# HGRN2 mixer, head by head: projections and gated norm placed inside the scan, tokens kept for the merge, other outputs moved to DRAM meanwhile

### Which function is being tuned?

```python
def _gla_scan(q, k, v, logf, s0):
    '''S_t = diag(f_t) S_{t-1} + k_t v_t^T, o_t = S_t^T q_t with per-channel log forget logf (chunked, exact).'''

def _hgrn2_mixer(q_raw, f_raw, i_raw, gate_raw, s0, lb, norm_w):
    q = q_raw.reshape(B, L, HG_HEADS, HG_DK) * HG_DK ** -0.5
    f = lb + (1.0 - lb) * jax.nn.sigmoid(f_raw.astype(jnp.float32))
    logf = jnp.log(f).reshape(B, L, HG_HEADS, HG_DK)
    k = (1.0 - f).reshape(B, L, HG_HEADS, HG_DK)
    v = i_raw.reshape(B, L, HG_HEADS, HG_DV)
    o, s_new = _gla_scan(q, k, v, logf, s0)
    return _gated_rmsnorm(o, gate_raw, norm_w), s_new

    # in the layer: q_raw, f_raw, i_raw, gate_raw and merge are columns of x @ w_in
    g = jax.nn.sigmoid(merge).reshape(B, L, 3, D)
    m = (g[:, :, 0] * (o_a @ w_branch[0]) + g[:, :, 1] * (o_b @ w_branch[1])
         + g[:, :, 2] * (o_c @ w_branch[2]))
```

### Which lines change?

The projection is no longer a stage of its own. `hgrn2` projects the four tiles of head 0, and then puts the products for the next head's four tiles, in pieces of a third of a tile, behind each level of the current head's scan, and in halves of such pieces between its blocks; weight splits, copies out of PSUM, and the norm and gate of the head before lie between the levels on their engines. The norm of the samples moves into `recurrent_samples`. To make room, the outputs of the other two mixers (4.2 MB) are stored to DRAM at the start, their place serves the scan's buffers, and `merge` loads them back. The split tokens stay on chip through `merge`, which does not load them again. The state update in a block becomes one VectorE operation.

```diff
-def recurrent_samples(c, name, states, o, q, k, vT, decay, beta=None):
+def recurrent_samples(c, name, states, o, q, k, vT, decay, beta=None, norm=None):
...
+            if norm:
+                pe.wait_ge(s["sq"], 1)
+                pe.matmul(ps[:, TURN, 0:NPR], c.ones[:], t[:], start=True, stop=True).then_inc(s["ss"], 1)
...
+            if norm:
+                act.wait_ge(s["ss"], 1)
+                act.activation(w[:], ps[:, TURN, 0:NPR], ACT.Ln, bias=c.eps[:], scale=1.0 / P).then_inc(s["ln"], 1)
+                act.wait_ge(s["ln"], 1)
+                act.activation(w[:], w[:], ACT.Exp, scale=-0.5).then_inc(s["r"], 1)
...
+            if norm is None:
+                dve.tensor_copy(o[:, :, TP:T], ps[:, OUT, 0:NPR].rearrange("p (h b) -> p h b", b=NB))
+            else:
+                weight, gate = norm
+                link(dve.tensor_copy(qc[:], ps[:, OUT, 0:NPR]))
+                dve.tensor_tensor(t[:], qc[:], qc[:], ALU.mult).then_inc(s["sq"], 1)
+                dve.wait_ge(s["r"], 1)
+                link(dve.scalar_tensor_tensor(qc[:], qc[:], weight[:], w[:], ALU.mult, ALU.mult))
...
-def hgrn2(c):
+def hgrn2(c, x):
...
-        z = sb("z", [P, 16, T])
-        with ExitStack() as cx:
-            x = Tokens(c, "hx", lambda n, sh, dt: cx.enter_context(nc.sbuf_tensor(f"hx_{n}", sh, dt)))
-            project(c, "hgp", dr["w_hg"], 16, z, x, z[:, 8:16], H4)
+        z = sb("z", [P, 2, 4, T])
...
+            raw, w2 = s2("raw", [P, 2, KT, P]), s2("w2", [P, 2, 2, KT, P], FR)
...
+            place = lambda k: c.o01[:, k, 0:TP]
+            by_chunk = lambda t: t.rearrange("p (i t) -> p i t", t=BLK)
+            E, Z, qg, kd = (place(0), place(1)), (place(2), place(3)), place(4), place(5)
+            kt, vt = place(6), place(7)
+            norm = kt
...
+            KINDS = (F, Q, V, GATE)
+            NTILES = 4 * H4
+            VT, KTB, PROJ = 2, 4, 6
...
+            def tile(t):
+                return t // 4, KINDS[t % 4]
...
+                sp.dma_start(raw[:, 0], dr["w_hg"][4 * F]).then_inc(s["raw0"], 16)
+                sp.dma_start(raw[:, 1], dr["w_hg"][4 * Q]).then_inc(s["raw1"], 16)
                 sp.dma_start(up[:], dr["squares"]).then_inc(s["in"], 16)
+                sp.dma_start(nw[:], dr["hg_norm"]).then_inc(s["in"], 16)
+                sp.wait_ge(x.s["here3"], 16)
+                sp.dma_start(dr["s_o"], c.o01[:]).then_inc(s["spilled"], 16)
+                for t in range(2, NTILES):
+                    h, kind = tile(t)
+                    sp.wait_ge(s["split"], t - 1)
+                    sp.dma_start(raw[:, t % 2], dr["w_hg"][4 * kind + h]).then_inc(s[f"raw{t % 2}"], 16)
+                sp.wait_ge(s["qg"], H4 - 1)
+                sp.wait_ge(s["gated"], H4 - 1)
+                sp.wait_ge(s["vt"], H4 - 1)
+                sp.wait_ge(s["mm"], (H4 - 1) * NL)
                 states.load(sp)
...
+            @block.gpsimd
+            def _(pool):
+                def split(t):
+                    j = t % 2
+                    pool.wait_ge(s[f"raw{j}"], 16 * (t // 2) + 16)
+                    if t >= 2:
+                        pool.wait_ge(s["projected"], NW * (t - 1))
+                    pool.tensor_copy(w2[:, j, 0], raw[:, j]).then_inc(s["w_high"], 1)
+                    pool.wait_ge(s["w_high"], t + 1)
+                    pool.tensor_tensor(w2[:, j, 1], raw[:, j], w2[:, j, 0], ALU.subtract).then_inc(s["split"], 1)
+
+                def gated(h):
+                    pool.wait_ge(s["normed"], h + 1)
+                    pool.tensor_tensor(o[:, h, 0:TP], o[:, h, 0:TP], z[:, h % 2, GATE, 0:TP], ALU.mult).then_inc(s["gated"], 1)
+
+                for t in range(6):
+                    split(t)
+                pool.wait_ge(s["spilled"], 16)
+                for h in range(H4):
+                    G = Gs[:, h % 2, 0:TP]
+                    pool.wait_ge(s["G"], h + 1)
+                    for l in range(LEV):
+                        n = h * LEV + l
+                        hs = 1 << l
+                        v = lambda t: t.rearrange("p (i u x) -> p i u x", u=2, x=hs)
+                        Gv, Ev = v(G), v(E[n % 2])
+                        anchor = Gv[:, :, 0, hs - 1:hs].to_broadcast([P, TP // (2 * hs), hs])
+                        if n >= 2:
+                            pool.wait_ge(s["Z"], n - 1)
+                        pool.tensor_tensor(Ev[:, :, 1], Gv[:, :, 1], anchor, ALU.subtract)
+                        pool.tensor_tensor(Ev[:, :, 0], anchor, Gv[:, :, 0], ALU.subtract).then_inc(s["D"], 1)
+                        if l == 1:
+                            Gc = by_chunk(G)
+                            if h:
+                                pool.wait_ge(s["ktc"], h)
+                            pool.tensor_tensor(by_chunk(kd), Gc[:, :, BLK - 1:BLK].to_broadcast([P, NBLK, BLK]), Gc, ALU.subtract).then_inc(s["kd0"], 1)
+                            if h and h + 1 < H4:
+                                split(4 * h + 5)
+                        if l == 3 and h + 1 < H4:
+                            split(4 * h + 6)
+                        if l == 4 and h:
+                            gated(h - 1)
+                        if l == 6 and h + 1 < H4:
+                            split(4 * h + 7)
+                            if h + 2 < H4:
+                                split(4 * h + 8)
+                gated(H4 - 1)
+
+            @block.tensor
+            def _(pe):
+                def piece(t, n, part):
+
+                    u = NW * t + n
+                    out = ps[:, PROJ + u % 2, 0:W]
+                    if part == 0:
+                        pe.wait_ge(s["split"], t + 1)
+                        if u >= 2:
+                            pe.wait_ge(s["copied"], u - 1)
+                    for k in range(4 * part, 4 * part + 4):
+                        if u == 0 and k % 2 == 0:
+                            pe.wait_ge(x.s["low"], k // 2 + 1)
+                        mm = product(pe, out, w2[:, t % 2], x, k, third(n), k == 0, k == KT - 1)
+                    if part:
+                        mm.then_inc(s["projected"], 1)
+
+                def whole(t, n):
+                    piece(t, n, 0)
+                    piece(t, n, 1)
+
+                def squares_of(h):
+                    pe.wait_ge(s["sq"], h + 1)
+                    pe.wait_ge(s["oc"], NBLK * (h + 1))
+                    for n in range(2):
+                        mm = pe.matmul(ps[:, KTB + n, :], c.ones[:], norm[:, n * 512:(n + 1) * 512], start=True, stop=True)
+                    mm.then_inc(s["ss"], 1)
+
+                def level(h, l):
...
+                for t in range(4):
+                    for n in range(NW):
+                        whole(t, n)
+                for h in range(H4):
+                    nxt = 4 * (h + 1) if h + 1 < H4 else None
+                    pe.wait_ge(s["k"], h + 1)
+                    pe.wait_ge(s["copied"], NW * (4 * h + 2))
+                    for l in range(-1, LEV):
+                        level(h, l)
+                        if l == 0 and h:
+                            squares_of(h - 1)
+                        if l == 1:
+                            if h:
+                                pe.wait_ge(s["Su"], NBLK * h)
+                            pe.wait_ge(s["copied"], NW * (4 * h + 3))
+                            for i in range(NBLK):
+                                t_ = pe.transpose(ps[:, VT + i // 4, (i % 4) * P:(i % 4 + 1) * P], z[:, h % 2, V, i * BLK:(i + 1) * BLK], c.ident[:])
+                            t_.then_inc(s["vt"], 1)
+                        if nxt:
+                            whole(nxt + (l + 1) // 3, (l + 1) % 3)
+                    pe.wait_ge(s["kd"], h + 1)
+                    if h:
+                        pe.wait_ge(s["ln"], h)
+                    for i in range(NBLK):
+                        t_ = pe.transpose(ps[:, KTB + i // 4, (i % 4) * P:(i % 4 + 1) * P], kd[:, i * BLK:(i + 1) * BLK], c.ident[:])
+                    t_.then_inc(s["turned"], 1)
+                    if nxt:
+                        whole(nxt + 2, 2)
+                    pe.wait_ge(s["ktc"], h + 1)
+                    pe.wait_ge(s["vtc"], h + 1)
+                    pe.wait_ge(s["qg"], h + 1)
+                    pe.wait_ge(s["wide"], h + 1)
+                    pe.wait_ge(s["widest"], h + 1)
+                    for i in range(NBLK):
+                        n = h * NBLK + i
+                        t = slice(i * BLK, (i + 1) * BLK)
+                        if i >= 2:
+                            pe.wait_ge(s["oc"], n - 1)
+                            pe.wait_ge(s["Su"], n - 1)
+                        pe.matmul(ps[:, VT + n % 2, 0:P], by_chunk(kt)[:, i, :], by_chunk(vt)[:, i, :], start=True, stop=True)
+                        if i:
+                            pe.wait_ge(s["Su"], n)
+                        pe.matmul(ps[:, KTB + n % 2, 0:P], S[:, h, :], qg[:, t], start=True, stop=False)
```

(245 more changed lines are left out.)

21 lines of the change are left out of this document (9 added, 12 removed).

### Where does the old version spend its time?

The page is one execution under the profiler, slowest core; times in us unless marked ns, Lnnn a source line. Parts: engine busy times, 40 slices in busy tenths (PEclk is TensorE's granted clock), DMA queues, the critical chain, the costliest instruction groups (busy, mean ns, idle before and its releaser), DMA issues. The chain is left out here.

```text
span 3023.8 us, 41416 instructions
## 1 busy us (share of the span) xinstructions
PE 2556.7 (85%) x16111; PEld 2037.2 (67%) x16111; DVE 1257.7 (42%) x2180; ACT 975.9 (32%) x1342; POOL 713.9 (24%) x545
## 2 busy tenths in 40 slices
PE   8999799969978993995545699999798997999991
PEld 7866456669957992994443688888445535777870
DVE  1032366555236663005673110111242106888876
ACT  1100277632222222014431211111000116777764
POOL 2230155433303334232332111110000250011002
PEclk9999599989957996997556899999997998999995
DMA  4452700021100002110000311110212009999986
GB/s 128 96 168 82 186 1 1 2 107 48 45 28 9 1 1 88 42 42 30 1 1 32 115 42 42 44 50 14 104 71 92 0 0 348 390 390 385 395 323 255
DMA packets 84909, 317.46 MB, mean 105 GB/s; under 512 B 14669, under 2 KB 35933, under 8 KB 64085
## 3 DMA queue, kind: packets, MB, share of 16 engines
q1 hardware_dynamic: 62854, 257.81, 23.8%
q10 hardware_dynamic: 13328, 32.37, 3.2%
q0 software_dynamic: 8608, 25.65, 2.4%
HBM read 281.43 MB, written 38.55 MB: 106 GB/s over the span
## 5 line engine op out<-in xcount | busy, mean ns | idle before, releaser
L2454 DVE TENSOR_TENSOR ex_low<-ex_raw,ex_high 128x2048 fp32r<-128x2048 f32 x138 | 308.8, 2286 | 143.7 <-ACT ex_high L2450 142.9
L2450 ACT ACTIVATE ex_high<-ex_raw 128x2048 fp32r<-128x2048 f32 x138 | 256.3, 1910 | 26.0 <-ACT o L2644 14.6
L172 PE MATMUL ps<-mg_high,mg_wg 128*128 128x344 f32 x576 | 191.4, 332 | 41.3 <-POOL mg_wg L2024 41.3
L174 PE MATMUL ps<-mg_low,mg_wg 128*128 128x344 f32 x576 | 184.7, 321 | 0.0
L173 PE MATMUL ps<-mg_high,mg_wg 128*128 128x344 f32 x576 | 184.6, 320 | 0.0
L1035 POOL TENSOR_SCALAR np_z<-np_z,np_sm 128x640 f32<-128x640 f32 (+12 forms) x128 | 125.4, 1004 | 231.7 <-DVE np_sm L1001 231.7
L2042 PE MATMUL ps<-o,mg_wb 128*128 128x344 f32 x576 | 170.4, 452 | 0.0
L172 PE MATMUL ps<-hx_high,hgp_w 128*128 128x344 f32 x384 | 123.8, 323 | 41.9 <-DVE hx_low L164 41.9
L2465 PE MATMUL ps<-ex_high,ex_xh 128*128 128x512 f32 x368 | 150.1, 408 | 8.3 <-DVE ex_xl L2688 8.3
L2466 PE MATMUL ps<-ex_high,ex_xl 128*128 128x512 f32 x368 | 146.8, 399 | 0.0
L2467 PE MATMUL ps<-ex_low,ex_xh 128*128 128x512 f32 x368 | 146.6, 398 | 0.0
(11 more groups left out here) (526 smaller groups left out, 6025.0 us busy)
## 6 DMA issues: line engine op xcount, KB each, us to landing
ex_raw<-in_w_eg SPq DMA_DIRECT2D x46, 1024.0 KB, 7.2
ex_raw<-in_w_eu SPq DMA_DIRECT2D x46, 1024.0 KB, 9.5
ex_raw<-in_w_ed SPq DMA_DIRECT2D x46, 1024.0 KB, 9.7
mg_raw<-in_w_mg SPq DMA_DIRECT2D x24, 512.0 KB, 3.8
scratch_s_rows<-o ACTq DMA_DIRECT2D x23, 512.0 KB, 8.7
dnp_w<-in_w_dn SPq DMA_DIRECT2D x16, 512.0 KB, 3.6
hgp_w<-in_w_hg SPq DMA_DIRECT2D x16, 512.0 KB, 3.7
ns_pg<-in_cache ACTq DMA_DIRECT2D x32, 192.0 KB, 2.8
```

Of the source, the lines that this page charges most:

```text
L172: pe.matmul(out, w[:, 0, k, :], x.high[:, k, tokens], start=first, stop=False)
L174: return pe.matmul(out, w[:, 0, k, :], x.low[:, k, tokens], start=False, stop=final)
L2450: act.activation(self.high[:, q], self.raw[:, q], ACT.Copy).then_inc(self.high_done[q], 1)
L2454: eng.tensor_tensor(self.low[:, q], self.raw[:, q], self.high[:, q], ALU.subtract).then_inc(self.low_done[q], 1)
```

### How long did it take before?

| | before |
|---|---|
| time, median of 3 runs | 3023.57 us (3020.3 to 3026.98) |
| profiled execution: time / span | 3025.53 / 3023.8 us |
| TensorE matmul busy | 2556.7 us, 85% of the span |
| VectorE busy | 1257.7 us, 42% |
| ScalarE busy | 975.9 us, 32% |
| GpSimd busy | 713.9 us, 24% |

### What did the forecast say?

TensorE bounds the projection; in the scan VectorE bounds the levels and turns between engines the blocks. Terms -137 + 66 - 8 - 7 - 7 = -93 us give 2930 us, range 2902 to 2960.

### What happened to the run time?

The kernel now needs 2.8% less time.

The changed kernel takes 2939.49 us (median of 4 runs, 2934.7 to 2942.75) against 3024.4 us before: a ratio of 0.9719, with a 95% interval of 0.9701 to 0.9738, or 85 us less. The profiled executions are 91 us apart (2932.9 and 3023.8), but 8 of those lie ahead of the changed stage: it starts at 1173.06 us here and at 1181.05 before, and in three more kernels with the same code up to there it started at 1179.86, 1180.46 and 1174.90.

The account below looks back on a forecast made before the run.

Parts of the forecast that it names:

- The projection leaves the path and the decay of head 0 overlaps its last tile: Before the scan: twelve of sixteen tiles leave the path, 137 us; head 0's decay and first differences overlap projection, 8 less.
- Heads 0 to 2 become bound by TensorE: In the scan: pieces of 46 us, own matmuls 16, gaps 9 make 71 instead of 49 us per head; 66 back.
- The clock comes up to near its full level: In the scan: TensorE, nearly always busy, runs a head's own matmuls in an estimated 16 us, 25 before.
- The rival, 1.2 GHz throughout and 3062 us: In the scan: TensorE stays at 1.2 GHz, heads 0 to 2 about 115 us each, 3062 us; chance of slower 0.04.
- The norm costs 4 us in head 3 and nothing in heads 1 and 2: In the scan: of the 27 us norm stage, 4 us go into head 3; none counted for heads 1 and 2.
- The norm's stage leaves, 11 us less after the last head: Behind the scan: the 27 us stage goes, about 11 stay and 5 enter the samples; with head 3's 4, 7 less.
- The merge starts 7 us earlier, behind the outputs that come back: At the merge's start: a 27 us wait for tokens becomes 20 us behind 4.2 MB of returning outputs, 7 less.

### Why was the prediction right, and which term of it was too small?

The kernel became faster by 85 us, and 93 us had been forecast (2930 us, 2902 to 2960). **The main cause is the filling of TensorE's gaps.** Before, twelve of the sixteen weight tiles' products ran for 137 us as a stage of their own, while TensorE was idle about half of the scan that followed. With the same products put back in a row behind each head, and everything else of the change kept, the kernel took 2988.4 us: the filling is worth 49 us. By the traces of heads 0 to 2, about 33 us of that is idle time of TensorE that is now used, and 17 us is busy time, shorter for the same matmuls: in head 0 the scan's own ran at a granted clock of 0.91 and not 0.58. The other 35 us (3023.5 us before, measured beside it, to 2988.4) are the surroundings. The traces show 30 of them up to the merge's first product: 18 us less for the norm and the samples behind the scan, 5 less for the merge's start, a first product 10 us earlier, 2 less up to head 3, and 5.5 us more in head 3, which now carries a norm. The rest lies behind that product, where executions of the same code differ by about 8 us.

Point by point:

- *The projection leaves the path and the decay of head 0 overlaps its last tile, 145 us less.* Measured 145.5: 9.9 between the first load and the first product, 135.6 from there to the first level. The sum was right, but partly by luck. The overlap with the last tile gave 6.7 us where 8 were counted. The earlier first product, on the first quarter of the tokens, was not counted, nor that head 0's four tiles would then take 54.6 us instead of 46.0, with 5 us of waits and a granted clock of 0.82 in their first 30 us; these two nearly cancel.
- *Heads 0 to 2 become bound by TensorE, 71 us each instead of 49.* Right in mechanism. With the norm of heads 0 to 2 left out they took 72.7, 71.1 and 71.3 us, with 61 to 63 us of TensorE (46 us of pieces, the rest the scan's own matmuls, 25 us before and 16 by my estimate) and 9 to 11 us idle. In the changed kernel the wait for the next head's decay is 6.9 us in each of the heads 0 to 2.
- *The clock comes up to near its full level.* The granted clock was 0.91 in head 0 against 0.57 before, with TensorE busy for 60 of 72 us instead of 25 of 48. With the pieces in a row it was 0.58 in head 0's levels and blocks and 1.00 in the pieces. The rival, 1.2 GHz throughout and 3062 us, did not come: a product in the scan took 0.16 us, not 0.28.
- *The norm costs 4 us in head 3 and nothing in heads 1 and 2.* This is the term that was mis-sized, and for heads 1 and 2 it was put at nothing without a reason. Heads 1 and 2 took 80.5 and 79.9 us, not 71, and with the norm and gate of heads 0 to 2 left out the kernel took 2915.8 us, 24 us less: heads 1 to 3 lost 9.4, 8.6 and 7.8 us. What an engine does for the last head stands, in its order, ahead of what the next level of this head waits for: GpSimd stood 4.67 us for the scaling before the gate, and level 5's differences behind it came late. 15 of the 26 us that heads 1 to 3 lost lie between the factors of level 4 and level 5, where the gate stands. With the gate alone put behind level 6, these heads lost 5.0, 3.0 and 1.8 us in the traces, and the kernel took 2933.6 us, 6 us less, with intervals that overlap. ScalarE spent 4.7 us on Ln and Exp, 2.6 of them in two table loads, but the levels around them took 11.8 us in heads 1 and 2 with the norm and without it. What makes the other 11 us stays open.
- *The norm's stage leaves, 11 us less after the last head.* Measured 18.3 us less, norm and samples together; the 7 us beyond the forecast made up for a part of what the norm cost inside the scan.
- *The merge starts 7 us earlier, behind the outputs that come back.* Measured 5.5: 17.0 us from its first load to its first product instead of 22.5, with the transfers at 356 GB/s over the 20 us around it.

The Trainium skill, "ScalarE: Activation LUTs", section "Table sets: the hidden batching unit", has a set with both ln and exp, so that an Ln followed by an Exp would need one load. The trace doesn't show that for this program: it loads 1.28 us before the Ln and 1.28 us again before the Exp.

### What carries over to other kernels?

Where one stage is bound by TensorE and the next leaves it half idle, laying the first into the gaps of the second can pay even though each step of the second grows: here 46 us of products per head made it 20 to 22 us longer with the norm left out, and 22 to 32 us with it. The busier TensorE also held a higher clock. Judge work that is moved along with it not by the busy share of its engine but by its place in that engine's order: an operation that waits for another engine holds back all that stand behind it. Here the levels around an inverse root of 4.7 us grew by nothing in two of the three heads, and a gate of 2.4 us, which had to wait, stood where each head lost about 5 us. Put such an operation where the next thing in order isn't on the path, or count its wait.

### What did the runs show of the hardware?

In the kernel after, VectorE's multiplications by the factors took 0.68 or 0.69 us where GpSimd was idle, 0.8 to 1.8 us beside most of its work, and up to 2.75 us beside a weight split. The longest of them, GpSimd first, then VectorE:

```profile
1278.77 2.40 POOL L1818 TENSOR_TENSOR hg_w<-hg_raw,hg_w 128x1024 fp32r<-128x1024 f32 x1
```

```profile
1278.95 2.75 DVE L2064 TENSOR_TENSOR o<-hg_z,o 128x512 f32<-128x512 f32 x1 [1.17 <-issue]
1281.63 0.68 DVE L2065 TENSOR_TENSOR o<-hg_z,o 128x512 f32<-128x512 f32 x1
```

The first multiplication ended 0.5 us after the split, and the second, of the same shape, took 0.68 us right behind it. The Trainium skill, "GPSIMD Engine Reference", section "Specifications", says that GpSimd shares its SBUF interfaces with VectorE, and that VectorE's instructions with two SBUF inputs contend there; the trace agrees.
